# Blocks of the transposed activations beside the weight slots that precede their use, x in four pieces, the output by parts on the load queue

### What does this kernel compute?

```
f = swiglu_ffn(rms_norm(h, ffn1_pre_g), ffn1_w_gu, ffn1_w_down)     # w_gu 2048 x 11264, w_down 5632 x 2048
h = h + 0.5 * rms_norm(f, ffn1_post_g)
proj = rms_norm(h, mix_pre_g) @ w_in                                # 2048 x 10656
...                                                                 # y_a, y_b, gate_a, gate_b from proj
merged = sigmoid(gate_a) * (y_a @ w_branch_a) + sigmoid(gate_b) * (y_b @ w_branch_b)
h = h + rms_norm(merged @ w_out, mix_post_g)
f = swiglu_ffn(rms_norm(h, ffn2_pre_g), ffn2_w_gu, ffn2_w_down)
out = h + 0.5 * rms_norm(f, ffn2_post_g)
```

### What does the change do?

The first norm's gain vector is loaded and transposed by itself, from ScalarE's queue; the other vectors are all loaded on GpSimd's queue and transposed behind the ninth weight slot. x is loaded in four column pieces with a semaphore each, the identity ahead of the rest of the constants. At every seam `transposed_hi`, `transposed_lo` and `transpose_u` are cut into ranges of blocks: a few come before the first product, the others behind the first slots of the stage (`blocks_beside`), or, at the output projection, behind the last slots of the products before. The eight parts of h are made in four chunks, with blocks between them. The first weight slots' splits are placed between the blocks. The squares of the norm are taken some slots later. The output is stored in eight parts of 256 KB on the queue that loads the weights, in place of four of 512 KB on GpSimd's.

```diff
+            for c in range(D // CW):
+                for t in range(NT):
+                    cols = slice(c * CW, (c + 1) * CW)
+                    sp.wait_ge(h_ready, 2 * H_PARTS + NT * c + t + 1)
+                    sp.dma_start(out[0, t * P:(t + 1) * P, cols], F2[0][:, t, cols]).then_inc(out_done, 16)
+            sp.wait_ge(out_done, 16 * H_PARTS)
...
+            def blocks_hi(e, col, k0, k1):
+                for k in range(k0, k1):
                     act.wait_ge(ut_done, ut_base(e) + k + 1)
...
+            def blocks_hi_beside(e, col):
+
+                return [(j, lambda j=j: blocks_hi(e, col, 2 * j, 2 * j + 2)) for j in range(RING, KB // SB)]
+            def enter(e, col, first):
+
+                blocks_hi(e, col, 0, 4)
+                ahead(first, [LEAD])
+                blocks_hi(e, col, 4, 2 * RING)
...
-            act.dma_start(kc[:, :], consts).then_inc(c_in, 16)
-            act.dma_start(F1[0][:, :, :], x[0].rearrange("(t p) d -> p t d", p=P)).then_inc(x_in, 16)
+            x_cols = x[0].rearrange("(t p) d -> p t d", p=P)
+            act.dma_start(F1[0][:, :, 0:CW], x_cols[:, :, 0:CW]).then_inc(x_in[0], 16)
+            act.dma_start(kc[:, K_ID:K_SEL], consts[:, K_ID:K_SEL]).then_inc(id_in, 16)
...
-            for v, r, n in VECTORS[:N_VEC // 2]:
...
-            ahead(passes[0])
-            act.wait_ge(x_in, 16)
+            act.dma_start(vrows[R_F1:R_F1 + 16, 0, 0:P], rows(ffn[0][0][0])).then_inc(g1_in, 16)
+            for c in range(1, D // CW):
+                act.dma_start(F1[0][:, :, c * CW:(c + 1) * CW], x_cols[:, :, c * CW:(c + 1) * CW]).then_inc(x_in[c], 16)
+            act.dma_start(kc[:, K_SEL:K_END], consts[:, K_SEL:K_END]).then_inc(c_in, 16)
             act.wait_ge(vec_t, 1)
-            nc.scalar.activation(vec[:, :], ps[:, 4, 0:256], ACT.Copy).then_inc(vec_copied, 1)
+            nc.scalar.activation(vec[:, R_F1:R_F1 + 16], ps[:, 7, 0:16], ACT.Copy).then_inc(vec_copied, 1)
             act.wait_ge(vec_copied, 1)
-            transposed_hi(0, R_F1)
-            feed_forward(0, F1, ffn1, 0, p_lora)
-            ahead(p_lora, [LEAD])
-            transposed_hi(1, R_MIX)
+            ahead(passes[0], [0])
+            blocks_hi(0, R_F1, 0, 4)
+            ahead(passes[0], [1, 2])
+            blocks_hi(0, R_F1, 4, 2 * RING)
+            ahead(passes[0], [LEAD])
+
...
+            def x_landed():
+                for c in range(D // CW):
+                    act.wait_ge(x_in[c], 16)
+
+            feed_forward(0, F1, ffn1, 0, p_lora, [(6, x_landed)] + blocks_hi_beside(0, R_F1) + [(9, vectors_in_place)])
+            enter(1, R_MIX, p_lora)
...
-            walk(act, p_yb, split_hi(p_yb), [], (), skip=RING)
-            ahead(p_out)
-            transposed_hi(2, None)
-            carried = walk(act, p_out, split_hi(p_out), each_chunk(p_out, chunk_squares(p_out, 1, F2)), (), skip=RING)
+            fill = filler(in_steps(p_yb, split_hi(p_yb), [], [], skip=RING))
+            fill(13)
+            blocks_hi(2, None, 0, 2)
+            fill(1)
+            blocks_hi(2, None, 2, 4)
+            fill(2)
+            ahead(p_out, [0])
+            blocks_hi(2, None, 4, 6)
+            ahead(p_out, [1])
+            blocks_hi(2, None, 6, 8)
+            ahead(p_out, [2])
+            blocks_hi(2, None, 8, 10)
+            ahead(p_out, [LEAD])
+            blocks_hi(2, None, 10, 12)
+            carried = walk(act, p_out, split_hi(p_out), each_chunk(p_out, chunk_squares(p_out, 1, F2)),
+                           [(RING, lambda: blocks_hi(2, None, 12, 14)), (RING + 1, lambda: blocks_hi(2, None, 14, 16))], skip=RING)
...
-            transposed_hi(3, R_F2)
-            feed_forward(1, F2, ffn2, 4, None)
+            enter(3, R_F2, ffn2[0][0])
+            feed_forward(1, F2, ffn2, 4, None, blocks_hi_beside(3, R_F2))
...
-            def transposed_lo(e, col, first=None):
-                for k in range(KB):
-                    if first is not None and k == KB // 2:
-                        ahead(first, [LEAD])
+            def blocks_lo(e, col, k0, k1):
+                for k in range(k0, k1):
...
+            def blocks_lo_beside(e, col):
+
+                return [(j, lambda j=j: blocks_lo(e, col, 2 * j, 2 * j + 2)) for j in range(RING, KB // SB)]
+            def enter(e, col, first, h_chunk):
+                h_chunk(0)
+                h_chunk(1)
+                blocks_lo(e, col, 0, 4)
+                h_chunk(2)
+                blocks_lo(e, col, 4, 2 * RING)
+                ahead(first, [LEAD])
+                h_chunk(3)
...
+                def h_chunk(c):
                     for t in range(NT):
                         hc = h[:, t, c * CW:(c + 1) * CW]
                         V.scalar_tensor_tensor(out=hc, in0=f[:, t, c * CW:(c + 1) * CW], scalar=rstd(e, t), in1=hc,
                                                op0=ALU.mult, op1=ALU.add).then_inc(h_ready, 1)
...
-            ahead(passes[0])
-            dve.wait_ge(c_in, 16)
-            transposed_lo(0, R_F1)
...
+            ahead(passes[0], [0])
+            blocks_lo(0, R_F1, 0, 4)
+            ahead(passes[0], [1, 2])
+            blocks_lo(0, R_F1, 4, 2 * RING)
+            ahead(passes[0], [LEAD])
...
+            feed_forward(0, F1, ffn1, 0, p_lora, blocks_lo_beside(0, R_F1) + [(12, derived_vectors)])
+            enter(1, R_MIX, p_lora, post_norm(1, 0, F1, 0.5))
...
+                if k in (12, 13):
+                    blocks_lo(2, None, 2 * (k - 12), 2 * (k - 12) + 2)
...
+            for k in range(LEAD):
+                ahead(p_out, [k])
+                blocks_lo(2, None, 4 + 2 * k, 6 + 2 * k)
             merge_b(3)
-            ahead(p_out)
-            transposed_lo(2, None)
+            ahead(p_out, [LEAD])
+            blocks_lo(2, None, 10, 12)
...
-            post_norm(3, 1, F2, 1.0)
-            transposed_lo(3, R_F2, ffn2[0][0])
-            feed_forward(1, F2, ffn2, 4, None)
-            post_norm(5, 2, F2, 0.5)
+            enter(3, R_F2, ffn2[0][0], post_norm(3, 1, F2, 1.0))
+            feed_forward(1, F2, ffn2, 4, None, blocks_lo_beside(3, R_F2))
+            h_chunk = post_norm(5, 2, F2, 0.5)
+            for c in range(D // CW):
+                h_chunk(c)
...
-            def transpose_u(e, src, nth):
-                for k in range(KB):
-                    if src is None and k % 4 == 0:
+            def transpose_u(e, src, nth, k0, k1):
+
+                for k in range(k0, k1):
+                    if nth == 0 and k % (CW // P) == 0:
+                        pe.wait_ge(x_in[k // (CW // P)], 16)
+                    if nth == 0 and k == 3:
+                        pe.wait_ge(vec_copied, 1)
+                    if src is None:
                         pe.wait_ge(mg_ready, k // 4 + 1)
...
+            def blocks_beside(e, src, nth):
+                return [(0, lambda: transpose_u(e, src, nth, 4, 8))] + [
+                    (j, lambda j=j: transpose_u(e, src, nth, 2 * j + 6, 2 * j + 8)) for j in range(1, 5)]
...
-            pe.wait_ge(c_in, 16)
-            pe.wait_ge(vr_in, 16 * (N_VEC - N_VEC // 2))
-            pe.wait_ge(vr_in_a, 16 * (N_VEC // 2))
-            nc.tensor.transpose(ps[:, 4, 0:P], vrows[:, 0, 0:P], ident)
-            nc.tensor.transpose(ps[:, 4, P:2 * P], vrows[:, 0, P:2 * P], ident).then_inc(vec_t, 1)
-            pe.wait_ge(vec_copied, 1)
-            pe.wait_ge(x_in, 16)
-            transpose_u(0, F1[0], 0)
-            feed_forward(0, F1, ffn1, 0)
-            transpose_u(1, F1[0], 1)
+            def turn_vectors():
+
+                pe.wait_ge(c_in, 16)
+                pe.wait_ge(vr_in, 16 * N_VEC)
+                pe.wait_ge(ut_lo, ut_base(0) + 13)
+                nc.tensor.transpose(ps[:, 4, 0:P], vrows[:, 0, 0:P], ident)
+                nc.tensor.transpose(ps[:, 4, P:2 * P], vrows[:, 0, P:2 * P], ident).then_inc(vec_t, 1)
+
+            pe.wait_ge(id_in, 16)
+            pe.wait_ge(g1_in, 16)
+            nc.tensor.transpose(ps[:, 7, 0:16], vrows[R_F1:R_F1 + 16, 0, 0:P], ident[0:16, 0:16]).then_inc(vec_t, 1)
+            transpose_u(0, F1[0], 0, 0, 4)
+            feed_forward(0, F1, ffn1, 0, blocks_beside(0, F1[0], 0) + [
+                (8, turn_vectors), (15, lambda: pe.wait_ge(vec_copied, 2))])
+            transpose_u(1, F1[0], 1, 0, 4)
...
-            walk(pe, p_yb, product(p_yb, lambda u, k: ythi[:, 8 + k, :], lambda u, k: ytlo[:, 8 + k, :]))
-            transpose_u(2, None, None)
-            walk(pe, p_out, from_u(p_out, 2))
-            transpose_u(3, F2[0], 2)
-            feed_forward(1, F2, ffn2, 3)
+            fill = filler(in_steps(p_yb, product(p_yb, lambda u, k: ythi[:, 8 + k, :], lambda u, k: ytlo[:, 8 + k, :]), [], []))
+            fill(10)
+            transpose_u(2, None, None, 0, 2)
+            fill(1)
+            transpose_u(2, None, None, 2, 4)
+            fill(3)
+            transpose_u(2, None, None, 4, 6)
+            fill(1)
+            transpose_u(2, None, None, 6, 8)
+            fill(1)
```

(126 more changed lines are left out.)

### Where does the old version spend its time?

The page is one execution under the profiler, slowest core; times in us unless marked ns, Lnnn a source line. Parts: engine busy times, 40 slices in busy tenths (PEclk is TensorE's granted clock), DMA queues, the critical chain, the costliest instruction groups (busy, mean ns, idle before and its releaser), DMA issues.

```text
span 2546.4 us, 31751 instructions
## 1 busy us (share of the span) xinstructions
PE 2390.2 (94%) x12010; PEld 1943.1 (76%) x12010; DVE 1413.5 (56%) x1672; ACT 1060.4 (42%) x1393; POOL 127.8 (5%) x177
## 2 busy tenths in 40 slices
PE   7999999999989999998788977789899999999997
PEld 5888888888878777786567845678688888888885
DVE  4555544445555558979954454555554454455454
ACT  5444434444446645543232224434544443444442
POOL 0000000000000012210001030000000000000000
PEclk9999999999999999999898978899999999999998
DMA  6666556666557555675481033366566656666653
GB/s 227 190 188 190 189 192 195 191 185 192 191 156 226 174 167 181 194 250 160 142 237 52 9 95 99 102 221 191 159 188 190 190 188 194 194 190 189 190 183 131
DMA packets 225605, 443.79 MB, mean 174 GB/s; under 512 B 22574, under 2 KB 24796, under 8 KB 223836
## 3 DMA queue, kind: packets, MB, share of 16 engines
q1 hardware_dynamic: 206720, 397.72, 51.5%
q0 software_dynamic: 9488, 39.76, 4.7%
q10 hardware_dynamic: 9292, 4.87, 0.7%
HBM read 423.42 MB, written 18.87 MB: 174 GB/s over the span
## 4 chain that ended last, share of the span: by engine, by line
PE 84%; DVE 11%; DMA 2%; ACT 2%; issue 1%; POOL 0%; SPq 0%; DVEq 0%; ACTq 0%; POOLq 0%
PE ps L1306 25%; PE ps L1308 25%; PE ps L1307 25%; DVE wlo L809 3%; DVE z L1062 2%; DVE zt L1057 2%; DMA raw<-in_w_in 1%; PE ps L1344 1%; PE ps L1535 1%; PE ps L1494 1%; PE ps L1520 1%; PE ps L1327 1%; PE ps L1510 1%; PE ps L1536 1%; DVE h L866 1%
## 5 line engine op out<-in xcount | busy, mean ns | idle before, releaser
L809 DVE TENSOR_TENSOR wlo<-raw,whi 128x1024 fp32r<-128x1024 f32 (+1 forms) x760 | 930.4, 1228 | 916.1 <-ACT whi L464 913.9
L464 ACT ACTIVATE whi<-raw 128x1024 fp32r<-128x1024 f32 (+1 forms) x760 | 801.8, 1058 | 1113.8 <-PE ps L1308 1026.7
L1306 PE MATMUL ps<-whi,uhi 128*128 128x512 f32 (+1 forms) x2208 | 873.9, 396 | 30.1 <-DVE wlo L809 29.9
L1307 PE MATMUL ps<-wlo,uhi 128*128 128x512 f32 (+1 forms) x2208 | 863.6, 391 | 0.0
L1308 PE MATMUL ps<-whi,ulo 128*128 128x512 f32 (+1 forms) x2208 | 863.3, 391 | 0.0
L1306 PEld LDWEIGHTS ps<-whi,uhi 128*128 128x128 f32 x2208 | 417.6, 189 | 131.0 <-DVE wlo L809 38.6
L1308 PEld LDWEIGHTS ps<-whi,ulo 128*128 128x128 f32 x2208 | 417.5, 189 | 87.2
L1307 PEld LDWEIGHTS ps<-wlo,uhi 128*128 128x128 f32 x2208 | 418.0, 189 | 83.0
L1306 PE MATMUL ps<-whi,hthi 128*128 128x512 f32 x704 | 274.2, 389 | 0.0
L1308 PE MATMUL ps<-whi,htlo 128*128 128x512 f32 x704 | 273.9, 389 | 0.0
L1307 PE MATMUL ps<-wlo,hthi 128*128 128x512 f32 x704 | 273.9, 389 | 0.0
(11 more groups left out here) (260 smaller groups left out, 1489.0 us busy)
## 6 DMA issues: line engine op xcount, KB each, us to landing
raw<-in_ffn_w_gu SPq DMA_DIRECT2D x352, 512.0 KB, 3.6
raw<-in_ffn_w_down SPq DMA_DIRECT2D x176, 512.0 KB, 3.7
raw<-in_w_in SPq DMA_DIRECT2D x160, 512.0 KB, 3.7
raw<-in_w_out SPq DMA_DIRECT2D x32, 512.0 KB, 4.2
raw<-in_w_branch_a SPq DMA_DIRECT2D x16, 512.0 KB, 4.3
raw<-in_w_branch_b SPq DMA_DIRECT2D x16, 512.0 KB, 3.8
gate_dram<-gst_g POOLq DMA_DIRECT2D x8, 512.0 KB, 4.6
gbuf<-gate_dram POOLq DMA_DIRECT2D x8, 512.0 KB, 4.2
```

Of the source, the lines that this page charges most:

```text
L464: nc.scalar.activation(whi[:, s, :, 0:p.width], raw[:, s, :, 0:p.width], ACT.Copy).then_inc(hi_ready, 1)
L809: V.tensor_tensor(wlo[:, s, :, 0:p.width], raw[:, s, :, 0:p.width], whi[:, s, :, 0:p.width].bitcast(F32), ALU.subtract).then_inc(lo_ready, 1)
L1306: mm(o, at, w_, start=(j == 0 and k == 0), stop=False)
L1307: mm(o, at, l_, start=False, stop=False)
```

### What were the times without the change?

| what | before |
|---|---|
| time, median of 3 runs (lowest, highest) | 2553.21 us (2552.71, 2554.07) |
| the profiled execution's own time, and its span | 2548.16 us, 2546.4 us |
| busy, share of the span: TensorE, VectorE, ScalarE, GpSimd | 94%, 56%, 42%, 5% |
| granted TensorE clock, mean of the span | 0.969 |
| granted clock in 24.1 to 746 us, 770 to 1683.6 us, 1800.6 to 2528.5 us | 1.00, 0.94, 1.00 |
| TensorE busy in 770 to 1683.6 us | 818.14 us |
| entry to the mixer: last product before it ends, first one after it starts | 752.35 us, 769.14 us |
| DMA, mean over the span | 174 GB/s |

### Did it help?

Run time went down by 1.1%.

| what | before | after |
|---|---|---|
| time, median (lowest to highest) | 2552.96 us (2549.10 to 2554.07, 4 runs) | 2522.97 us (2521.01 to 2523.74, 4 runs) |
| ratio after to before, 95% interval | | 0.9892 (0.9879 to 0.9904) |
| span of the profiled execution | 2546.4 us | 2522.0 us |
| TensorE busy, granted clock | 2390.2 us, 0.969 | 2387.4 us, 0.973 |

The kernel became 30.0 us faster by the medians; the interval, times 2552.96 us, is 24.5 to 30.9 us. The two traces differ by 24.4 us. I had said 2533 us and at least 2527.

A forecast was written before the change was run, and what follows sets the result against it. The prediction took TensorE to bound the kernel almost everywhere, with gains only in the seams: 8 + 3 + 3 + 5 + 1 = 20 us, from 2553.2 to 2533 us, 8 times in 10 between 2527 and 2542 us.

The forecast's parts named there:

- 32 transposes are TensorE's own work, 7 us at 0.22 us each, and done beside products they still cost that.: At the seams, 32 transposes take about 7 us of TensorE, 0.22 us each, and cost the same when done beside products.
- Entry to the output projection: Between branch product and output projection, 12.9 us: all but 7 us of transposes can go; VectorE stays busy, so 5 us won.
- Entries to the mixer and to the second feed-forward: Gaps of 16.8 and 17.0 us: two h chunks and two blocks suffice; less 5.3 us of transposes, 3 us won each.
- The start: Before the first product: it comes near 11 us, 13 us sooner, with 5.3 us of transposes moved behind it; about 8 us won.
- The end: Output stores: issue by part on the load queue is worth about 1 us; latency and tail stay.
- The rival: In the mixer: denser seams lower TensorE's clock, costing another 3%, 25 us, ending at 2558 us; no chance of its own given.

### Why the prediction missed: the seams were the right place, the transposes and the end were priced wrongly

**Main cause.** The change won 30.0 us (2552.96 to 2522.97 us; 27.9 us in a second comparison; 24.4 us between the two traces), mainly because TensorE's idle time at the seams and behind the last product went: 21.6 of the 24.4 us in the traces. Putting one part back at a time cost 8.7 us for the entry to the output projection, 8.0 us for the entries to the mixer and to the second feed-forward together, 3.8 us for the output's queue and 2.9 us for the start: 23.4 us in sum, of 27.9. The prediction had all of these with the right sign, but 20 us and 2533 us, with 2527 us as the least.

**"32 transposes are TensorE's own work, 7 us at 0.22 us each, and done beside products they still cost that."** This step failed, and the terms of the start and of the three entries hung on it. 0.22 us was read where TensorE comes out of a gap and runs at the lower of its two clocks: at the output projection's entry before, 23 transposes took 4.92 us without a wait at a granted clock of 0.50, 0.21 us each. Beside products the clock is 1.00 and a transpose starts every 0.11 us. There four of them delay the next product by 0.36 us, and with 104 more in the kernel its last product came 9.4 to 10.1 us later: 0.09 to 0.10 us each. So 24 transposes moved beside products cost about 2.4 us and not 5.3, and the 32 at the output projection about 3 us and not 7. A smaller part, 24 of the 128 transposes, ran at the full clock and were held to 0.19 to 0.20 us each by VectorE, which takes 0.39 us for a block of two. The Trainium skill, "TensorE: Matmul & The Clock Gate", Part 4 (PE-mode transpose), tells of about 275 ns for a 128x128 transpose in one kernel's context, for bf16. The record of one here (float32) is 273 ns at the full clock, which agrees as a duration, and 421 ns at the lower one; but the records overlap, and only the distance between starts is a price.

**Entry to the output projection, 5 us predicted.** The trace gives 9.1 us, and put back alone it cost 8.7. The 12.6 us gap between products vanished whole, and only the 3 us of transposes and little waiting came back. The fear that VectorE's work there would hold TensorE up was not borne out: TensorE is busy for 22.30 of 22.30 us across that seam.

**Entries to the mixer and to the second feed-forward, 3 us each predicted.** 4.2 and 4.0 us in the trace. The gap between products went from 16.8 to 8.6 us as reckoned (norm 4.9 us, two chunks, two blocks). Behind it stood about 2.4 us of transposes, not 5.3, but also a cost I had left out: the first slot now falls into the spell of the lower clock that follows the gap. At the second feed-forward the granted clock of that slot's stretch is 0.66, and its products stand 0.43 us apart until 1779.35 us and then 0.23. It took 4.38 us instead of 3.02. Before, most of the transposes sat in that spell, at a granted clock of 0.50.

**The start, 8 us predicted.** Here the term was too large. The first product came 11.3 us sooner (12.85 us, against 11 predicted), and 5.9 us were given back: 2.5 us because the first slot ran at the lower clock (5.49 us for 3.02), the rest for transposes and small waits. Up to the end of the first feed-forward 5.4 us remained. With the old start the kernel took only 2.9 us more, and by the trace at most 1.4, because the mixer is about 3 us longer in every trace with the new start (830.7 to 832.0 us, against 828.7 in both with the old one). Of the 3.2 us between the kernel before and the changed one, 2.2 us are lost in the first two turns of the second branch product, where TensorE stays longer at the lower clock (28.65 us for the same 120 matmuls instead of 26.41, granted clock 0.83 and 0.89 instead of 0.93 and 0.95), and 1.0 us in a longer wait for one weight slot. Why those spells last longer and that slot lands later with the new start is open.

**The end, 1 us predicted, "latency and tail stay".** This step failed too, by mechanism. The stretch behind the last product shrank by 4.9 us. 2.0 us of it is between the last part of h and the last store's landing (4.3 us before, 2.3 after). 2.9 us is GpSimd's closing DRAIN, 2.85 us long, which started only after the last landing when GpSimd had issued and awaited the stores, and is now over before h is done. With four parts on the load queue only 0.7 us of the 4.9 was lost, so the queue more than the size of the parts was the cause. The Trainium skill, "DMA: Bandwidth & Descriptors", section "Latency and other measured facts", gives about 1 us to the first byte for a DMA on GpSimd's software path and about 0.6 us for one on the hardware path. As an estimate from these two figures the move would win 0.4 us, which is in the direction of the trace; no run here measures the first byte, and the DRAIN was the larger part.

**The rival, 25 us lost to the clock in the mixer.** It did not happen at that size: the 2.2 us above are what the mixer lost to the clock. Its granted clock is 0.93 in both traces, that of the span 0.969 before and 0.973 after.

**The base.** With the terms corrected by the trace the sum is 24.4 us, and 2553.2 us less that is 2529 us: inside my range, while the median of 2523 us is not. This is the other half of the miss. I read the savings in one execution of the kernel before, of 2548.16 us, and subtracted them from the median, 2553.2 us. That execution was a quick one with a granted clock of 0.969. Of 14 later executions of the same kernel the eight at 0.966 or 0.967 took 2551.2 to 2553.6 us and the four at 0.969 to 0.971 took 2546.8 to 2549.5 us, while the changed kernel always had 0.973 or 0.974 and 2521.0 to 2524.0 us. So the 3 to 6 us by which the medians differ more than the traces go with the clock of the kernel before. That the change removed what lowers it is not shown, since no slower execution of the kernel before has a trace.

### What carries over to other kernels?

When work is to be moved under a bottleneck engine, price it by how much it delays the next instruction there, and at the clock that it will run at there: behind a gap a transpose cost 0.21 us, among products 0.10. Charge the first work behind a gap at the lower clock if the transposes that used to sit there are taken away. Before savings read in one profiled execution are subtracted from a median, compare that execution's time and granted clock with those of the others. At the end of a program read what the issuing engine does after its last landing: a store that is issued elsewhere may take a closing instruction off the path with it.

### What did the runs show of the hardware?

A 128x128 float32 transpose starts 0.21 us after the one before it at a granted clock of 0.50 (records of 421 ns) and 0.11 us after it at 1.00 (273 ns); between products it delays the next one by 0.09 to 0.10 us. GpSimd's closing DRAIN takes 2.85 us when it follows directly on the landing of its own stores. In the changed kernel its record is 4.2 us long, but it starts under a GpSimd instruction of 1.6 us and ends 2.7 us behind that one. Until 18.3 us of the changed kernel the clock column reads 1.00 while products stand 0.43 us apart, as at 1.2 GHz; the durations in the rows have to be trusted there. The same work of the mixer took 828.7 us or 830.7 to 832.0 us depending on the kernel's start, 2.2 of the 3.2 us through longer spells at the lower clock.
